# Encoder layer on eight cores: the last norm, store and next load go tile by tile in the down projection, the memory output moves to other banks, and a pair's last sums go behind the next tiles

### Which function is being tuned?

```python
h = rms_norm(x, norm_mix)
qa, ka, va, cq, ckv, kr = split(h @ w_in)
o_a = dilated_attention(qa, ka, va, positions)      # 8 heads, three dilations
q_b, k_b, v_b = from cq, ckv, kr                    # 4 heads, low-rank latents, rotary part
o_b = dense_attention(q_b, k_b, v_b)                # 4096 x 4096, bidirectional
mixed = concat([rms_norm(o_a, gout_a), rms_norm(o_b, gout_b)])
x = x + mixed @ w_out
hq = rms_norm(x, norm_mem_q)
mo = cross_attention(hq @ w_mq, rms_norm(mem, norm_mem_kv) @ w_mkv)   # 256 memory tokens, 4 heads
x = x + mo @ w_mo
hf = rms_norm(x, norm_ffn)
x = x + (silu(hf @ w_gate) * (hf @ w_up)) @ w_down  # 1024 -> 2816 -> 1024
return rms_norm(x, norm_final)
```

### Which lines change?

- `final` works on one tile at a time: as soon as both halves of a tile have come out of the down projection, ScalarE squares it and takes its root (`final_root`, before: four roots at once), and VectorE takes the reciprocal and multiplies. Tiles 0 to 2 of block g are done at steps 51, 55 and 59 of the same iteration, tile 3 at step 1 of the next.
- SyncE stores each tile when it is ready and issues the load of the next x for a tile after the following tile's store; the order was four stores, then four loads.
- The memory output uses banks 4, 5 and 0, 1 in turns (before 6, 7 / 4, 5 / 0, 1 / 4, 5), and the transposes ahead of it banks 6 and 7 (before 4 and 5). The down projection, which uses banks 6 and 7, waits for the copy of these transposes out of their banks instead of the residual add of the memory output.
- `D5`, the reciprocals and the normalisation of query block 7 move behind the first up projections of the second pass; those of block 15 move into the output projection of the first token block, where six of the eight sums for the output norms are moved as well.

```diff

-        def load_x2(n):
-            for tt in range(4):
-                if n >= 2:
-                    e.wait_ge(sem("st%d" % tt), 16 * (n - 1))
-                e.dma_start(out=X[n % 2][:, tt, :], in_=tokens(x, 4 * n + tt)).then_inc(sem("xl%d" % (n % 2)), 16)
+        def load_x2(n, tt):
+            if n >= 2:
+                e.wait_ge(sem("st%d" % tt), 16 * (n - 1))
+            e.dma_start(out=X[n % 2][:, tt, :], in_=tokens(x, 4 * n + tt)).then_inc(sem("xl%d" % (n % 2)), 16)

...

-        def store(g):
-            for tt in range(4):
-                e.wait_ge(sem("yf"), 4 * g + tt + 1)
-                e.dma_start(out=tokens(out, 4 * g + tt), in_=X[g % 2][:, tt, :]).then_inc(sem("st%d" % tt), 16)
+        def store(g, tt):
+            e.wait_ge(sem("yf"), 4 * g + tt + 1)
+            e.dma_start(out=tokens(out, 4 * g + tt), in_=X[g % 2][:, tt, :]).then_inc(sem("st%d" % tt), 16)

...
                 load_mix(0)
-                load_x2(0)
+                for tt in range(4):
+                    load_x2(0, tt)
                 e.dma_start(out=gmq, in_=bcast_row(g_memq)).then_inc(sem("gmq"), 16)
...
         e.wait_ge(sem("wbf"), 48)
-        load_x2(1)
+        for tt in range(4):
+            load_x2(1, tt)
         e.dma_start(out=wd, in_=wd_bf).then_inc(sem("wd"), 16)
...
             if g >= 1:
-                store(g - 1)
+                for tt in range(4):
+                    store(g - 1, tt)
+                    if g + 1 < 8 and tt > 0:
+                        load_x2(g + 1, tt - 1)
                 if g + 1 < 8:
-                    load_x2(g + 1)
+                    load_x2(g + 1, 3)
             if g + 2 < 8:
                 load_mix(g + 2)
-        store(7)
+        for tt in range(4):
+            store(7, tt)
         for tt in range(4):
...
                 e.wait_ge(sem("ev"), 96)
+            if k == 50:
+                e.wait_ge(sem("nc5"), 8)
             return RAWB[k % 4]
...
             e.wait_ge(sem("ah"), q + 1)
+            b0 = 2 * (sl % 3) if q < 15 else 0
             for i in range(2):
-                ins = e.matmul(out=ps[2 * (sl % 3) + i], lhsT=ones32, rhs=accH[:, i * 512:(i + 1) * 512], start=True, stop=True)
+                ins = e.matmul(out=ps[b0 + i], lhsT=ones32, rhs=accH[:, i * 512:(i + 1) * 512], start=True, stop=True)
             ins.then_inc(sem("den5"), 1)
...

+            e.wait_ge(sem("P5"), SLOT_OF[7, None] + 1)
             for mt in range(2):
...
             if hp == 1:
-                e.wait_ge(sem("P5"), SLOT_OF[7, None] + 1)
-                e.wait_ge(sem("nc5"), 8)
+                e.wait_ge(sem("P5"), SLOT_OF[7, 31] + 1)
             for qb in range(8):
...
                 ne += 1
+                if hp == 1 and qb == 1:
+                    D5(7)
             for qb in range(8):
...
             PV5(hp * 8 + 7, 30)
-            D5(hp * 8 + 7)

...
             if n == 0 and c == 0:
-                e.wait_ge(sem("P5"), len(SLOTS))
+                e.wait_ge(sem("P5"), SLOT_OF[15, 31] + 1)
                 e.wait_ge(sem("nc5"), 16)
...
                 ins.then_inc(sem("o1"), 1)
+                if n == 0 and tt == 0:
+                    for c in ((2, 3), (4, 5, 6, 7))[w]:
+                        mix_sums(0, c)
+                    if w == 1:
+                        D5(15)
             if 21 <= k < 25:
...
                 i = k - 40
-                e.wait_ge(sem("mo"), 4 * n + 3 + i)
+                if i == 0:
+                    e.wait_ge(sem("mo"), 4 * n + 4)
                 for t in range(2):
                     for h in range(4):
-                        ins = e.transpose(out=psT[4 + i][:, 4 * t + h, :], in_=motok[:, 2 * i + t, h * 128:(h + 1) * 128], identity=ident)
+                        ins = e.transpose(out=psT[6 + i][:, 4 * t + h, :], in_=motok[:, 2 * i + t, h * 128:(h + 1) * 128], identity=ident)
                 ins.then_inc(sem("mtrn"), 1)
             if k in (43, 44, 46, 47):
                 tt = (43, 44, 46, 47).index(k)
-                base = (6, 4, 0, 4)[tt]
-                e.wait_ge(sem("moT"), 2 * n + (1, 2, 2, 2)[tt])
-                if tt == 0:
-                    e.wait_ge(sem("mo"), 4 * n + 4)
-                if tt == 2 and g >= 0:
+                base = (4, 0, 4, 0)[tt]
+                e.wait_ge(sem("moT"), 2 * n + 1 + tt // 2)
+                if tt == 1 and g >= 0:
                     e.wait_ge(sem("gt"), 22 * (g + 1))
-                if tt == 3:
-                    e.wait_ge(sem("r2"), 4 * n + 2)
+                elif tt == 1:
+                    e.wait_ge(sem("P5"), len(SLOTS))
+                if tt >= 2:
+                    e.wait_ge(sem("r2"), 4 * n + tt - 1)
                 for half in range(2):
...
                 e.wait_ge(sem("pre"), 8 * n + 5 + tt)
-                if tt < 2:
-                    e.wait_ge(sem("r2"), 4 * n + 3)
-                elif tt == 3:
+                if tt == 0:
                     e.wait_ge(sem("r2"), 4 * n + 4)
-                elif g >= 0:
+                if tt == 2 and g >= 0:
                     e.wait_ge(sem("h1"), 22 * (g + 1))
...
                         e.wait_ge(sem("y2"), 8 * g + q - 1)
-                    elif q == 0 and g + 1 < 8:
-                        e.wait_ge(sem("r2"), 4 * (g + 1) + 1)
+                    elif g + 1 < 8:
+                        e.wait_ge(sem("moT"), 2 * (g + 1) + 1 + q)
                     if g == 0 and q == 0:
...

-        for c in range(8):
+        for c in range(2):
             mix_sums(0, c)
...
             sl = SLOT_OF[q, None]
+            c0 = 1024 * (sl % 3) if q < 15 else 0
             e.wait_ge(sem("den5"), q + 1)
             if q >= 1:
                 e.wait_ge(sem("ob"), q)
-            e.activation(out=rec5, in_=psum[:, sl % 3 * 1024:sl % 3 * 1024 + 1024], func=AF.Ln).then_inc(sem("P5"), 1)
+            e.activation(out=rec5, in_=psum[:, c0:c0 + 1024], func=AF.Ln).then_inc(sem("P5"), 1)
             e.wait_ge(sem("P5"), sl + 1)
...
                 out_of_bank(k, qn[0][:, blk512(qb)], ps[RAWB[k % 4]])
+                if hp == 1 and qb == 1:
+                    reciprocals(7)
                 if hp == 0 and qb % 4 == 1:
...
             numerators(hp * 8 + 7)
-            reciprocals(hp * 8 + 7)

...

-        def roots(col, name):
+        def roots(col, n, name):

             e.wait_ge(sem("sq"), nsq)
-            e.activation(out=small[:, col:col + 4], in_=small[:, col:col + 4], func=AF.Sqrt, bias=EPS, scale=1.0 / D).then_inc(sem(name), 1)
+            e.activation(out=small[:, col:col + n], in_=small[:, col:col + n], func=AF.Sqrt, bias=EPS, scale=1.0 / D).then_inc(sem(name), 1)

...

-        def final_square(g, tt):
+        def final_root(g, tt):
             e.wait_ge(sem("y2"), 8 * g + 2 * tt + 2)
             square(X[g % 2][:, tt, :], 32 * (g % 2) + 16 + tt)
+            roots(32 * (g % 2) + 16 + tt, 1, "rtf")

...
             mix_square(0, c)
+        reciprocals(15)
         for g in range(-1, 8):
             for k in range(60):
                 if k == 0:
                     if g >= 1:
-                        final_square(g - 1, 3)
-                        roots(32 * ((g - 1) % 2) + 16, "rtf")
+                        final_root(g - 1, 3)
                     if g + 1 < 8:
...
                 if g >= 0 and k in (48, 52, 56):
-                    final_square(g, (k - 48) // 4)
+                    final_root(g, (k - 48) // 4)
                 if g + 1 < 8:
                     front(g + 1, k)
-        final_square(7, 3)
-        roots(32 + 16, "rtf")
+        final_root(7, 3)

...
                 out_of_bank(k, kn[0][:, blk512(qb)], ps[RAWB[k % 4]])
+                if hp == 1 and qb == 2:
+                    normalise(7)
                 if hp == 0 and qb % 4 == 3:
...
                 e.tensor_tensor(out=accH, in0=accD[:, 0:1024], in1=accD[:, 1024:2048], op=ALU.add).then_inc(sem("ah"), 1)
-            normalise(hp * 8 + 7)

...
                                        in1=X[n % 2][:, tt, :], op0=ALU.mult, op1=ALU.add).then_inc(sem("r1"), 1)
+            if n == 0 and k == 17:
+                normalise(15)
             if 19 <= k < 23:
...
                 tt = (44, 45, 47, 48).index(k)
-                base = (6, 4, 0, 4)[tt] * 512
+                base = (4, 0, 4, 0)[tt] * 512
                 e.wait_ge(sem("o2"), 4 * n + tt + 1)
...
             col = 32 * (g % 2) + 16
-            if tt == 0:
-                inverse("rtf", g + 1, col, 4, "rcf")
-                e.wait_ge(sem("y2"), 8 * g + 8)
+            inverse("rtf", 4 * g + tt + 1, col + tt, 1, "rcf")
+            e.wait_ge(sem("y2"), 8 * g + 2 * tt + 2)
             e.scalar_tensor_tensor(out=X[g % 2][:, tt, :], in0=X[g % 2][:, tt, :], scalar=small[:, col + tt:col + tt + 1], in1=gfi,
...
                     down_out(g, (k - 46) // 2)
-                if g >= 1 and 1 <= k < 5:
-                    final(g - 1, k - 1)
+                if g >= 0 and k in (51, 55, 59):
+                    final(g, (k - 51) // 4)
```

(12 more changed lines are left out.)

### Where does the old version spend its time?

One profiled execution on the slowest core, in us unless ns is written; L12 is line 12 of the kernel. 1 busy time (PEld: TensorE's weight loads), 2 busy tenths in 40 slices (PEclk: granted clock), 3 DMA queues, 4 the chain that ended last, 5 costly groups with the idle time before them and its releaser, 6 DMA issues.

```text
span 2746.5 us, 41741 instructions; the slowest of 8 cores (2737.1 to 2746.5 us)
## 1 busy us (share of the span) xinstructions
PE 2501.5 (91%) x14337; PEld 1100.9 (40%) x14600; DVE 1577.9 (57%) x1774; ACT 1361.3 (50%) x1787; POOL 257.8 (9%) x390
## 2 busy tenths in 40 slices
PE   5999989998999989999978989989899898998997
PEld 2444434444333333333334434434344343443443
DVE  6666555556999977999934434353343433434442
ACT  2455447777887867888743323323233232332311
POOL 1000011100000000100101102011020111201120
PEclk9999999999999999999979999999999999999999
DMA  9745354557990002200142233152331423423141
GB/s 195 198 124 154 100 132 91 100 120 159 109 114 21 5 8 39 77 24 12 47 150 91 94 100 109 38 163 83 107 117 52 149 69 115 124 67 116 55 153 54
DMA packets 148025, 263.35 MB, mean 96 GB/s; under 512 B 60128, under 2 KB 101088, under 8 KB 145248
## 3 DMA queue, kind: packets, MB, share of 16 engines
q0 software_dynamic: 37552, 120.09, 19.3%
q1 hardware_dynamic: 110272, 140.59, 18.6%
HBM read 240.18 MB, written 65.54 MB: 111 GB/s over the span
## 4 chain that ended last, share of the span: by engine, by line
PE 74%; DVE 10%; issue 6%; DMA 5%; ACT 4%; DVEq 0%; ACTq 0%; another core or an unknown queue 0%; SPq 0%; POOL 0%; POOLq 0%
PE psum L934 11%; PE psum L911 9%; PE psum L919 9%; PE psum L597 7%; PE psum L729 6%; PE psum L704 5%; DVE arena L1447 5%; PE psum L823 4%; PE psum L709 3%; DMA arena<-x 3%; PE psum L622 3%; PE psum L648 2%; PE psum L885 2%; PE psum L593 2%; PE psum L841 2%
## 5 line engine op out<-in xcount | busy, mean ns | idle before, releaser
L1447 DVE TENSOR_TENSOR arena<-arena 128x2048 f32<-128x2048 f32 x240 | 555.1, 2313 | 41.7 <-ACT arena L1106 19.6
L1106 ACT ACTIVATE arena<-psum 128x1024 bf16<-128x1024 f32 x512 | 496.4, 1022 | 116.5 <-PE psum L709 106.7
L1204 ACT ACTIVATE arena<-psum 128x512 f32<-128x512 f32 x176 | 104.9, 596 | 492.1 <-PE psum L911 491.9
L911 PE MATMUL psum<-arena 128*128 128x512 bf16 x1382 | 330.5, 380 | 6.7 <-DMA arena<-wu_bf 3.3
L919 PE MATMUL psum<-arena 128*128 128x512 bf16 x1363 | 332.8, 384 | 2.4
L934 PE MATMUL psum<-arena 128*128 128x512 bf16 x1365 | 312.0, 379 | 13.1 <-DVE arena L1514 11.2
L1544 DVE SCALAR_TENSOR_TENSOR arena<-arena,psum 128x512 f32<-128x512 f32 x176 | 120.8, 687 | 288.9 <-ACT arena L1204 287.8
L704 PE MATMUL psum<-arena 128*128 128x512 bf16 x993 | 261.6, 379 | 15.1 <-ACT arena L1106 11.0
L729 PE MATMUL psum<-arena 128*128 128x512 bf16 x993 | 261.0, 381 | 14.6 <-ACT arena L1064 10.1
L1127 ACT ACTIVATE arena<-arena 128x1024 bf16<-128x1024 f32 x96 | 101.0, 1052 | 285.4 <-DVE arena L1527 131.1
L597 PE MATMUL psum<-arena 128*128 128x512 bf16 x937 | 217.9, 386 | 15.2 <-DVE arena L1282 7.7
(11 more groups left out here) (146 smaller groups left out, 2796.8 us busy)
## 6 DMA issues: line engine op xcount, KB each, us to landing
arena<-wg_bf POOLq DMA_DIRECT2D x176, 256.0 KB, 3.1
arena<-wu_bf POOLq DMA_DIRECT2D x176, 256.0 KB, 3.3
arena<-x SPq DMA_DIRECT2D x64, 512.0 KB, 9.5
out<-arena SPq DMA_DIRECT2D x32, 512.0 KB, 6.8
lat_d<-arena SPq DMA_DIRECT2D x8, 1024.0 KB, 7.7
wg_bf<-w_gate POOLq DMA_DIRECT2D x1, 5632.0 KB, 57.4
wu_bf<-w_up POOLq DMA_DIRECT2D x1, 5632.0 KB, 109.0
wd_bf<-w_down POOLq DMA_DIRECT2D x1, 5632.0 KB, 160.5
```

The costliest lines, as they stand in the source:

```text
L911: ins = e.matmul(out=ps[j % 2], lhsT=wgu[J % 3][:, 0, c, :], rhs=hgF[:, c, :], start=(c == 0), stop=(c == 7))
L1106: e.activation(out=PT5[G % 3][:, kt % 2, :], in_=psum[:, SLOT_OF[q, kt] % 3 * 1024:SLOT_OF[q, kt] % 3 * 1024 + 1024], func=AF.Exp, scale=S ...
L1447: e.tensor_tensor(out=accD, in0=accD, in1=PT5[G % 3].rearrange("p a b -> p (a b)"), op=ALU.add).then_inc(sem("ad"), 1)
```

### How long did it take before?

| | before |
|---|---|
| time, median of 3 (us) | 2746.04 (2744.26 to 2798.76) |
| profiled execution (us) | 2747.88 |
| span of its slowest core (us) | 2746.5 |
| spans of the eight cores (us) | 2737.1 to 2746.5 |
| mean granted TensorE clock | 0.969 to 0.975 |
| TensorE matmul busy | 2501.5 us, 91% |
| VectorE busy | 1577.9 us, 57% |
| ScalarE busy | 1361.3 us, 50% |
| chain that ended last | PE 74%, DVE 10%, issue 6%, DMA 5%, ACT 4% |

### Did it help?

Change in run time: -3.2%.

| | before | after |
|---|---|---|
| time, median (us) | 2745.18 | 2657.70 (2655.53 to 2658.51) |
| ratio after to before | | 0.9681 (95% interval 0.9662 to 0.9700) |
| span of the slowest core (us) | 2746.5 | 2654.2 |
| mean granted TensorE clock of the cores | 0.969 to 0.975 | 0.984 to 0.988 |
| chain that ended last | PE 74%, DVE 10%, DMA 5% | PE 78%, DVE 8%, DMA 3% |

The kernel became 87.5 us faster. The lines have moved: L823 of before (output projection) is L831 of after, the gate and up products L911 and L919 are L923 and L931, the down projection L934 is L946, the residual add L1482 is L1497, the final multiply L1534 is L1550, the transposes of the memory output L871 are L885, the quotient L1507 is L1524 and the denominators' sum L718 is L725.

What follows compares the result with a forecast made beforehand. TensorE, 91% busy, was taken to bound the kernel where the change acts. Gains of 69 (x), 11 (banks), 10 (pair ends) and 4 (end) less 4 (extra work) gave 90 us, so 2656 us, range 2638 to 2692.

Steps and rivals of the forecast that it cites:

- What bounds it: Token blocks: TensorE matmuls make the chain, broken once per block by x; each of six waits costs about 13 us.
- How much of it goes: Output projection's wait for x in six blocks: x lands just in time, 1.5 us kept per block, 69 us gained.
- The end of the kernel: After the last down projection: three final multiplies of 1.28 us go, 3.8 us gained.
- The banks: Down projection: its whole wait for the memory output's add goes, 11.2 us, counted as 11.
- The pair ends: Two pair ends: 11.3 us of waiting for their sums hidden behind other matmuls, 10 us gained together.
- The extra work: Extra reciprocals, roots and a later load of the down weights: perhaps 4 us lost.
- The strongest way to no gain: Down projection: VectorE waits for ScalarE between evictions, TensorE for a bank; 2.5 us on 32 tiles returns 80 us, 2736 us.

### Why was the prediction right?

The main cause of the measured gain of 87.5 us (2745.18 to 2657.70 us) is that x of the next token block no longer comes too late for the residual add of the output projection. With the tile-by-tile norm, store and load alone, put into the kernel before, the kernel gained 79.5 us (ratio 0.9711). What makes x come in time is that three of a block's four tiles are multiplied and on their way while the down projection still runs. With the multiplies put back behind the down projection, and all else as changed, the gain shrank to 20 us.

Step by step:

- **What bounds it.** The prediction said that matmuls make the chain in the token blocks, broken once per block by a wait for x, and that this wait costs about 13 us: 10.6 us of idleness and some 2.5 us because TensorE's clock has fallen. That held to within 1 us. The granted clock was 0.63 in the 12 us around the wait and 0.70 in the 8 us behind it, and is 1.00 in the same stretches after. With the tile-by-tile part alone, a block took 155.06 us instead of 167.48 (means of five), 12.4 less.
- **How much of it goes.** The prediction put the end of the last multiply where the first one's had been, 7.8 us behind the block's first gate product, gave the store and the load behind it 6 to 7 us each, so that x would land just in time, and kept 1.5 us of waiting per block as a reserve. The multiply ends there (7.7 us), the stores took 3.0 us and the loads 4.7 us (medians; 7.8 and 10.0 before), and no residual add waits for x any more. The gain of x with the shorter tail was predicted at 73 us and measured at 79.5.
- **The end of the kernel.** Predicted were 3.8 us, three multiplies. From the start of the last down-projection eviction to the end of the span it is 13.4 us before (2733.10 to 2746.5) and 7.6 us after (2646.61 to 2654.2). The difference of 5.8 us contains the three multiplies and a table load of 1.28 us ahead of the last root, which stood in the chain before (1.28 us on the root's line, against 0.21 us after). With the tile-by-tile part alone the same stretch takes 7.5 us.
- **The banks.** Here a term was sized wrongly: 11 us, the whole wait of the down projection for the memory output's add. With the other banks alone the ratio was 1.0002 (0.9979 to 1.0026). The wait of 11.2 us did go, but the transposes now write banks 6 and 7, which the last quotient still reads, so that their first half waits for all four tiles instead of three; that is 8.8 us in the same run, against 0.7 us before. A wait was moved a few steps ahead on the same engine. The new wait's condition stands in the diff, and the prediction gave it no price.
- **The pair ends.** Predicted were 10 us, measured with this part alone 6 us (3 to 9). Counted from the first score matmul, the first output projection came 15.2 us earlier, and 12.0 of them went again before the first gate product, as its second tile waits for the sum, the reciprocals and the roots in a row. The prediction named that chain and gave it too little.
- **The extra work.** 4 us were set aside for reciprocals and roots of single tiles and for the later load of the down weights. Little of that shows: TensorE waits nowhere for these roots, and of its waits only that of the gate products for their weights grew, from 3.3 to 4.5 us. The strongest way to no gain that the prediction named, that VectorE's wait for ScalarE between two evictions would hold up the down projection, did not come: it waits for nothing.

So the sum of 90 us came out near 87.5 us in part by luck, since terms cancelled: x and the end were 6.5 us too small, the banks about 11 us and the pair ends 4 us too large, and most of the 4 us of cost did not appear. The parts measured alone (79.5, 0 and 6) add up to 85.5 us; as far as intervals of 3 to 6 us either way can tell, they neither help nor hinder each other.

The disputed point of the mechanism, order or time, was put to two runs. With the old order of the queue (four stores, then four loads) and the early multiplies the kernel still gained 83 us, and x was late once, by 0.5 us; with the new order and late multiplies it gained 20 us. So the early multiplies carry the gain. The order alone does less: with late multiplies it shortened the six waits for x from 63.6 us to 51.8 and did not end them. The early multiplies do two things that no run here parts: the last multiply ends 7.7 us behind the block's first gate product (13.5 us before, 14.9 us with the multiplies put back), and fewer bytes are left to move behind it. Whether the new order gives a few us more beside the early multiplies stays open by the times: the intervals of that run (0.9685 to 0.9713) and of the whole change (0.9662 to 0.9700) overlap. The one trace of each speaks for it, with blocks of 154.1 us in the new order and 156.0 us in the old.

### What carries over to other kernels?

A wait for a load that is itself behind a store is mended at the store's producer: finish what can be finished while the previous stage's matmuls still run, and see when its last piece ends and how many bytes remain behind it. Price such a wait with the slow matmuls behind it, here 2.5 us on top of 10.6. When a buffer or bank is swapped to end one wait, look at who reads the new one last: a wait that leaves one line of the list may stand in another, and only the sum of both is gained.

### What was not expected of the hardware?

The same 512 KB load of x took 10.0 us (median) among seven other such transfers and the weights' loads, 9.0 us with the old order of the queue and early multiplies, where four loads follow one store, and 4.7 us in the changed kernel, where at most one store and one other load of x are beside it; the prediction had estimated 6 to 7. The rate differs less than that: 277 GB/s in the 13 us ahead of the wait before, with the transfer engines busy for 0.95 of it, and 209 GB/s in the 15 us there after, with 0.62. Where the loads of x crowd, the loads of the gate and up weights take longer too: at one block's start 3.6 and 3.7 us (medians) with x spread, 4.9 and 6.3 us with four loads in a row, 7.2 and 8.3 us in the kernel before. TensorE's wait for these weights was 12.9 us in all with four loads in a row and 4.5 us with them spread; in the kernel before it was 3.3 us.
